# Where the decay rows of a forgetting-attention stage are fetched, and which of a pair's two products comes first

### What does this kernel compute?

```python
log_f = jax.nn.log_sigmoid(f_logit + b_f)          # one value per token and head
cum = jnp.cumsum(log_f, axis=1)
s = einsum('bqhd,bkhd->bhqk', q, k) * scale
s = s + cum_q[..., :, None] - cum_k[:, :, None, :]  # the decay
s = where(k_pos <= q_pos, s, -1e30);  p = softmax(s);  o = p @ v
```

### What does the change do?

ACT no longer issues the DMAs of `CX`, nor waits for "cb". SyncE does it in its loop over the weight pieces: ahead of the pieces q1, k1, q2, ... q7 it waits for "cb" (the first time only) and issues four DMAs for pair 0, 1, 2, ... 7, each 6 partitions of 2 KB. Each pair has a signal of its own. In the scores of a pair the decay products come first (they now start the accumulation) and the products of queries and keys second (they now signal the bank full).

```diff
-        decay_in = signal("decay_in", 16)
+        decay_in = [signal(f"decay_in{p}", 16) for p in range(8)]
...
             def fox_job(x):
                 f = int(x[1])
+                if x == "k1" or x[0] == "q":
+                    decay_loads[count[0]] = f - (x == "q1")
...
                 elif kind == "score":
-                    scores(s, x, [(lambda u, i, n: (f_QT[half(u), x, tile(i)], f_KT[half(u), x, 0:n]), paired),
-                                  (decay_part(x), paired)],
-                           [by_act.at(s, f"q{x}"), by_dve.at(s, f"k{x}"), decay_in.at("all")])
+                    scores(s, x, [(decay_part(x), paired),
+                                  (lambda u, i, n: (f_QT[half(u), x, tile(i)], f_KT[half(u), x, 0:n]), paired)],
+                           [by_act.at(s, f"q{x}"), by_dve.at(s, f"k{x}"), decay_in[x].at("all")])
...
             queries(s, "q0", 0)
-            e.wait_ge(by_dve.at(s, "cb"))
-            for r in range(6):
-                for g in range(4):
-                    act.dma_start(CX[32 * g + r:32 * g + r + 1, :, :, :], CB[16 * r + g % 2:16 * r + 16:2, :, :]).then_inc(*decay_in.next("all"))
...
                     raw.dma_start(X[:, i, :], x_in[:, i, :]).then_inc(*x_loaded[i].next("first"))
+                if i in decay_loads:
+                    p = decay_loads[i]
+                    e.wait_ge(by_dve.at("fox", "cb"))
+                    for g in range(4):
+                        raw.dma_start(CX[32 * g:32 * g + 6, p, :, :], CB[2 * p + g % 2:96:16, :, :]).then_inc(*decay_in[p].next("all"))
                 if i in pair_loads:
```

More of the change, by code:

```diff
@@ L342, in program @@
         norm_in = [signal(f"norm_in{j}", 16) for j in range(2)]
-        decay_in = signal("decay_in", 16)
+        decay_in = [signal(f"decay_in{p}", 16) for p in range(8)]
         row_zero, row_in = signal("row_zero"), signal("row_in", 16)
         stored = [signal(f"stored{i}", 16) for i in range(NT)]
-        signals = [decay_in, row_zero, row_in, cst_in, *x_loaded, *x_again, *gain_in, *raw_in, *pair_in, weight_hi, weight_lo, weight_used, psum_full, scores_full,
+        signals = [*decay_in, row_zero, row_in, cst_in, *x_loaded, *x_again, *gain_in, *raw_in, *pair_in, weight_hi, weight_lo, weight_used, psum_full, scores_full,
                    turned_full, values_full, by_act, by_dve, by_pool, *gla_in, *cmp_in, mask_in, sink_in, bias_in, *norm_in, *stored]
@@ L352, in program @@
         beside_scans = [0]
-        homes, ring, ringed, at_home, pair_loads, pair_sums = [], {}, [], {}, {}, {}
+        homes, ring, ringed, at_home, pair_loads, pair_sums, decay_loads = [], {}, [], {}, {}, {}, {}
         def raw_of(i):
```

### What did one profiled run look like?

One profiled execution on the slowest core, in us unless ns is written; L12 is line 12 of the kernel. 1 busy time (PEld: TensorE's weight loads), 2 busy tenths in 40 slices (PEclk: granted clock), 3 DMA queues, 4 the chain that ended last, 5 costly groups with the idle time before them and its releaser, 6 DMA issues.

```text
span 1793.9 us, 24882 instructions
## 1 busy us (share of the span) xinstructions
PE 1761.2 (98%) x9776; PEld 1415.1 (79%) x9776; DVE 977.6 (54%) x2075; ACT 811.1 (45%) x1737; POOL 725.9 (40%) x441
## 2 busy tenths in 40 slices
PE   9999999999999999999999999999799999999997
PEld 6787877788888888888767897888577777887676
DVE  4558688554251525254876467655344243567764
ACT  5434455453332323244566445543164344446662
POOL 4534521154686868543212333333232324332222
PEclk9999999999999999999999999999899999999999
DMA  5322320153515151333222232123222322421212
GB/s 170 102 71 71 95 59 24 41 174 93 164 47 154 36 176 36 106 113 73 46 57 71 71 110 71 60 83 105 68 62 68 83 71 78 109 68 35 59 59 71
DMA packets 215415, 148.32 MB, mean 83 GB/s; under 512 B 52017, under 2 KB 197441, under 8 KB 215298
## 3 DMA queue, kind: packets, MB, share of 16 engines
q1 hardware_dynamic: 210592, 137.10, 27.0%
q10 hardware_dynamic: 4706, 9.63, 1.7%
HBM read 144.22 MB, written 2.10 MB: 82 GB/s over the span
## 4 chain that ended last, share of the span: by engine, by line
PE 87%; DVE 7%; ACT 3%; ACTq 1%; DMA 1%; issue 1%; POOL 0%; SPq 0%; DVEq 0%
PE PS L427 23%; PE PS L429 23%; PE PS L428 23%; PE PS L515 6%; PE PS L577 5%; PE PS L601 4%; PE PS L779 1%; ACT X L1179 1%; ACTq L1572 1%; DVE PS L1656 1%; DVE X L1659 1%; PE PS L1054 1%; PE PS L1033 1%; DVE PS L1675 1%; ACT Wh L1120 1%
## 5 line engine op out<-in xcount | busy, mean ns | idle before, releaser
L2290 POOL TENSOR_TENSOR Wl<-Wr,Wh 128x1024 fp32r<-128x1024 f32 (+3 forms) x367 | 599.5, 1654 | 1016.2 <-ACT Wh L1120 1015.9
L427 PE MATMUL PS<-XTl,Wh 128*128 128x512 f32 (+1 forms) x1096 | 413.1, 377 | 1.1 <-DVE KF L1694 0.8
L429 PE MATMUL PS<-XTh,Wh 128*128 128x512 f32 (+1 forms) x1096 | 408.3, 373 | 0.0
L428 PE MATMUL PS<-XTh,Wl 128*128 128x512 f32 (+1 forms) x1096 | 408.2, 372 | 0.0
L1120 ACT CAST Wh<-Wr 128x1024 fp32r<-128x1024 f32 (+5 forms) x274 | 249.3, 931 | 180.3 <-PE PS L429 92.5
L427 PE MATMUL PS<-Wl,XTh 128*128 128x512 f32 (+2 forms) x608 | 228.4, 376 | 15.7 <-POOL Wl L2290 13.2
L427 PEld LDWEIGHTS PS<-XTl,Wh 128*128 128x128 f32 x1096 | 206.6, 189 | 46.3 <-issue 11.0
L429 PEld LDWEIGHTS PS<-XTh,Wh 128*128 128x128 f32 x1096 | 206.5, 188 | 36.8
L428 PEld LDWEIGHTS PS<-XTh,Wl 128*128 128x128 f32 x1096 | 206.7, 189 | 34.7
L429 PE MATMUL PS<-Wh,XTh 128*128 128x512 f32 (+2 forms) x608 | 224.9, 370 | 0.0
L428 PE MATMUL PS<-Wh,XTl 128*128 128x512 f32 (+2 forms) x608 | 224.8, 370 | 0.0
(11 more groups left out here) (341 smaller groups left out, 2725.5 us busy)
## 6 DMA issues: line engine op xcount, KB each, us to landing
Wr<-in_w_in SPq DMA_DIRECT2D x38, 512.0 KB, 3.9
Wr<-in_fox_w_in SPq DMA_DIRECT2D x32, 512.0 KB, 4.2
Wr<-in_w_ffn_gate SPq DMA_DIRECT2D x22, 512.0 KB, 4.1
Wr<-in_w_ffn_up SPq DMA_DIRECT2D x22, 512.0 KB, 4.1
Wr<-in_swa_w_in SPq DMA_DIRECT2D x20, 512.0 KB, 4.0
WP<-in_w_ffn_down SPq DMA_DIRECT2D x9, 1024.0 KB, 8.5
Wr<-in_mla_w_in SPq DMA_DIRECT2D x16, 512.0 KB, 4.6
Wr<-in_mla_w_out SPq DMA_DIRECT2D x16, 512.0 KB, 3.5
```

What stands on the lines that cost most here:

```text
L427: pe.matmul(o, l[0], r[1], start=start, stop=False, skip_group_check=again)
L428: pe.matmul(o, l[1], r[0], start=False, stop=False, skip_group_check=again)
L429: return pe.matmul(o, l[0], r[0], start=False, stop=stop, skip_group_check=again)
L2290: ins = raw.tensor_tensor(l[:, cs], r[:, cs], h[:, cs].bitcast(F), sub)
```

### How long did it take before?

| what | value |
|---|---|
| runs, median (ends) | 1793.57 us (1793.27 to 1794.46) |
| the profiled execution, time | 1795.84 us |
| its span, first to last instruction | 1793.9 us |
| mean granted TensorE clock | 0.994 of full speed |
| busy: PE, DVE, ACT, POOL | 98%, 54%, 45%, 40% of the span |

### What was predicted before the run?

TensorE, 98% busy, bounds the kernel, with a 13.19 us gap because v0d's cast stands behind ACT's wait and 24 issues. 15.63 gained less 1.4 for bank waits is 14.2 us off 1793.57: 1779.4 us, range 1776.8 to 1783.8.

### Faster or slower?

The kernel now needs 0.79% less time.

The changed kernel takes **1780.03 us** (median of four runs, 1779.01 to 1780.61) against 1794.01 us before (four runs, 1793.27 to 1795.19): a ratio of 0.9921 with a 95% interval of 0.9904 to 0.9938, some 14 us. The forecast was 1779.4 us, within 1776.8 to 1783.8.

The account below looks back on a forecast made before the run.

Parts of the forecast that it names:

- ACT without its wait and its 24 issues: Before v0d in fox: v0d's cast comes early, TensorE never stops; gain 15.63 us, 13.35 gap and 2.28 clock.
- Rival 3: At v0d: it is late for another reason that stays, leaving only the bank waits, 1795.0 us; chance 1%.
- SyncE's new wait: Ahead of q1's load on SyncE: wait for "cb" and four issues delay q1, with four us of cover; cost nothing.
- both worst rows: For q1 on SyncE: 0.76 us per issue and 7.9 us to landing, q1 ready at 1283.0, still no stall.
- The order of the products: In pairs 2, 3, 4 and 6, the decay pass waits for the turn's group 2 bank: 4 x 0.35 = 1.4 us lost.
- Rival 1: On SyncE before q1: an issue from CB costs some 2 us, about 7 us lost, 1786.4 us; chance 6%.
- Rival 2: In the pairs' scores: row halves run one after the other, 2.36 us lost per pair, 1796.8 us; chance 2%.

### Why was the prediction right, point by point?

- *ACT without its wait and its 24 issues, 15.63 us.* Measured 15.65, gap and clock together. The runs sharpen the reason: the wait alone costs nothing, the issues behind it make the gap, and ScalarE may issue as many DMAs itself so long as no cast stands behind them all. Rival 3 did not occur. The Trainium skill's sentence that issue time is usually small relative to the DMA (DMA: Bandwidth & Descriptors, section "Issuing engines are not separate DMA queues") weighs the issue time against the transfer. Here it had to be weighed against the work behind it: 0.66 us of ScalarE for each small DMA, 24 times, in front of a cast that TensorE needed.
- *SyncE's new wait, cost nothing.* Right, but the cover was given as four us and is 1.57, so that it held was in part luck. Three terms were too small. CB is written 1.7 us later than assumed, counted from v0a's start (1268.69 - 1256.76 = 11.93 us against 1268.62 - 1258.38 = 10.24): one step of VectorE stands 2.0 us longer, because v0d is now split while VectorE writes CB, a ripple that was not foreseen, and VectorE's chain began 0.35 us earlier in this execution. The four issues took SyncE 3.08 us instead of 2.65. From q1's issue to the end of its split it took 8.02 us (1271.83 to 1279.85) instead of 4.2 + 3.4. In the run where ScalarE waits, no split falls beside VectorE's writes, and q1 is split at 1278.23 and taken at 1282.62: there the cover is 4.4 us, about what the prediction had (0.7 us of the difference is an earlier start of VectorE's chain, the rest the step that is not held). With the worst landing of the list, 7.9 us, q1 would have been late in the changed kernel: "still no stall" at both worst rows was too bold.
- *The order of the products, 1.4 us lost.* Measured 1.16. The hold was put at 0.35 us and is 0.38 or 0.39, in exactly the pairs named, and its cause, the bank of the turn's group 2, was right. That the sums lie so close is partly chance, for two small misses offset each other: four holds cost some 1.5 us, and pair 7, charged with nothing, gives 0.3 back: its hold of 0.38 is more than paid by the turn of pair 6, which finds its banks free earlier. In the kernel before, that turn waited 2.84 - 2.16 = 0.68 us, not the 0.39 that came from comparing its 2.73 with another turn's 2.34; a turn's row runs into the work behind it, so the step to the next work is the fair measure.
- *Rival 1 (SyncE late)* did not occur: an issue from CB took SyncE 0.67 us (median), 0.88 at most. But it would begin near 1.1 us per issue (0.70 + 1.57 / 4), far below the 2 us at which the prediction priced it; the run with eight issues comes to that edge the other way. *Rival 2 (row halves one after the other)* did not occur: the second pass lasts 2.36 us after the decay products as before them.

### What carries over to other kernels?

A string of small DMA issues is work on the engine that issues them: look at what stands behind it in that engine's list before looking at the transfer, and place the issues where nothing urgent follows. A wait for a producer in that list costs nothing by itself as long as what stands behind it has room, but it takes that room from the issues that follow. When a short pass is put in front of a long one over the same banks, it asks for all of them at once: check from the trace when each bank comes free before choosing the order, and choose it per iteration. A gap on TensorE of several microseconds should be priced with the slow matmuls behind it: here 2.3 us behind a gap of 13.2, 2.7 behind one of 6.8.

### What did the runs show that was not expected?

- **VectorE's short bf16 steps stand still for GpSimd's splits.** A cast of 32 x 512 from f32 to bf16 takes 0.41 us alone and 2.44 to 2.51 beside a split; two writes of CB take 0.73 alone and 4.79 beside two splits. With only v0d cast early, and so only its split beside VectorE's steps, all but one are short again. Not every step is held: a memset of the kernel after takes its 0.48 us beside the split of v0c. The hold seems to go the other way too: v0d's split, begun beside VectorE's scan, takes 3.33 us instead of 2.4 in the kernel after, and 3.31 or 3.32 in the eight other kernels that split it there. The Trainium skill (SBUF — State Buffer, section "SBUF: two separate sides") states that VectorE, in its two-port modes, and GpSimd take a shared pair of ports by an exclusive lock, and that the loser stands for the other's whole instruction; the ends of the long steps, 0.14 to 0.28 us behind POOL's, agree with it. Which mode these steps ran in no run shows. An earlier cast on ScalarE can thus delay a VectorE chain that seems to have nothing to do with it.
- **A pass of the two widest six-row products costs most of what all eight cost**: 0.31 us to the next pass for two of 512 columns, 0.43 for eight of 128 to 512, 2560 columns in all.
- **An issue from CB costs the same on both engines**: 0.67 us (median of 32) on SyncE in the changed kernel and 0.67 on ScalarE in the two runs in which ScalarE issues the same DMAs; 0.63 in the kernel before, where a DMA had 8 runs of 2 KB instead of 6. The load of a weight piece of 512 KB costs SyncE less in the same stretch, 0.37 to 0.45 us. So the time does not go by the bytes; what sets it no run shows.
